# Sample value products in two runs, first weight rounding on VectorE, and a last step without GpSimd, in an eight-core encoder layer

## The diff under test

Five things are edited. The sample's value products are taken out of each k and are run for four k at once, after k = 3 and after k = 7; the count w_used goes up by 2 at each run, where it went up by 1 after every odd k. VectorE rounds the first half tile of value weights, which ScalarE did. In the last step VectorE scales all eight output tiles; tiles 4 to 7 are then added by TensorE, as products with the identity that accumulate in PSUM, and copied out by ScalarE; tiles 0 to 3 are added by VectorE; GpSimd has no part. The output goes in three stores instead of four.

```diff
-Y_PIECES, Y_POOL = ((0, 2), (2, 4), (4, 5)), (5, 8)
+Y_TENSOR, Y_VECTOR = ((4, 6), (6, 8)), ((0, 4),)
...
+            sp.wait_ge(y_copied, 1)
+            store_y(*Y_TENSOR[0])
+            for n, piece in enumerate(Y_VECTOR):
                 sp.wait_ge(y_put, n + 1)
+                store_y(*piece)
...
-            def sample_values(k):
-                pe.wait_ge(sample_gained, k + 1)
-                for j in range(PAIRS):
...
+            def sample_values(ks):
+                pe.wait_ge(sample_gained, ks[-1] + 1)
+                for k in ks:
+                    w = w_raw[slot_of(W_V + k // 2)]
+                    for j in range(PAIRS):
...
-                pe.wait_ge(wv_high, k + 1)
+                pe.wait_ge(wv_high if k else wv_first_high, max(k, 1))
...
-                if not last:
-                    sample_values(k)
...
-                if last:
-                    mm = sample_values(k)
-                if k % 2:
-                    mm.then_inc(w_used, 1)
+                if k % 4 == 3:
+                    sample_values(range(k - 3, k + 1)).then_inc(w_used, 2)
...
+            pe.wait_ge(ple_put, 4)
+            for n, (lo, hi) in enumerate(Y_TENSOR):
+                pe.matmul(ps[:, Y_BANK[n], 0:(hi - lo) * OWN], ident[:, :], xa[:, lo:hi, :], start=True, stop=False)
+            for n, (lo, hi) in enumerate(Y_TENSOR):
+                pe.wait_ge(y_scaled, n + 1)
+                pe.matmul(ps[:, Y_BANK[n], 0:(hi - lo) * OWN], ident[:, :], yg[:, lo:hi, :], start=False, stop=True).then_inc(y_mm, 1)
...
-                if k != 1:
+                if k > 1:
                     split_values()
...
-            act.wait_ge(y_put_pool, 1)
-            act.dma_start(y_t[:, slice(*Y_POOL), :], xb[:, slice(*Y_POOL), :]).then_inc(y_out, 16)
+            for n, (lo, hi) in enumerate(Y_TENSOR):
+                act.wait_ge(y_mm, n + 1)
+                copy(xb[:, lo:hi, :], in_bank(Y_BANK[n], hi - lo)).then_inc(y_copied, 1)
+            act.wait_ge(y_copied, 2)
+            act.dma_start(y_t[:, lo:hi, :], xb[:, lo:hi, :]).then_inc(y_out, 16)
...
+                    dve.wait_ge(first_half_in, 16)
+                    dve.tensor_copy(w_part[s + 1][:, 0:D_ATTN], w_raw[s][:, 0:D_ATTN]).then_inc(wv_first_high, 1)
...
-            normed_sum(xb, xa, yg, Y_PIECES, y_put)
+            for lo, hi in Y_TENSOR + ((0, Y_TENSOR[0][0]),):
+                mul(yg[:, lo:hi, :], yg[:, lo:hi, :], over_tiles(rs[:, :], hi - lo)).then_inc(y_scaled, 1)
+            dve.wait_ge(y_scaled, 3)
+            for lo, hi in Y_VECTOR:
+                add(xb[:, lo:hi, :], xa[:, lo:hi, :], yg[:, lo:hi, :]).then_inc(y_put, 1)
...
-            mul(yg[:, last, :], yg[:, last, :], over_tiles(rs[:, :], Y_POOL[1] - Y_POOL[0])).then_inc(y_scaled_pool, 1)
-            pool.wait_ge(y_scaled_pool, 1)
-            add(xb[:, last, :], xa[:, last, :], yg[:, last, :]).then_inc(y_put_pool, 1)
```

More of the change, by code:

```diff
@@ L249, in build @@
         const_made, qs_zero, bias_s_zero = sem("const_made"), sem("qs_zero"), sem("bias_s_zero")
+        wv_first_high = sem("wv_first_high")
         wv_high, wv_low, wk_high, wk_low, w_used = sem("wv_high"), sem("wv_low"), sem("wk_high"), sem("wk_low"), sem("w_used")
@@ L265, in build @@
         gains_made, x_gained, scaled, g_put, n_sq, n_sum = sem("gains_made"), sem("x_gained"), sem("scaled"), sem("g_put"), sem("n_sq"), sem("n_sum")
-        x1_scaled, x1_put, x2_put, y_put = sem("x1_scaled"), sem("x1_put"), sem("x2_put"), sem("y_put")
-        y_scaled_pool, y_put_pool, last_sq = sem("y_scaled_pool"), sem("y_put_pool"), sem("last_sq")
+        x1_scaled, x1_put, x2_put, y_scaled, y_put = sem("x1_scaled"), sem("x1_put"), sem("x2_put"), sem("y_scaled"), sem("y_put")
+        y_mm, y_copied, last_sq = sem("y_mm"), sem("y_copied"), sem("last_sq")
         ple_mm, ple_put = sem("ple_mm"), sem("ple_put")
@@ L315, in build @@
         SUM_BANK = 4
+        Y_BANK = (2, 3)
         def set_end(i, g):
@@ L403, in _, with store_y @@
                 load(r)
-            for n, (lo, hi) in enumerate(Y_PIECES):
+            def store_y(lo, hi):
+                sp.dma_start(y_t[:, lo:hi, :], xb[:, lo:hi, :]).then_inc(y_out, 16)
+            sp.wait_ge(y_copied, 1)
+            store_y(*Y_TENSOR[0])
+            for n, piece in enumerate(Y_VECTOR):
                 sp.wait_ge(y_put, n + 1)
-                sp.dma_start(y_t[:, lo:hi, :], xb[:, lo:hi, :]).then_inc(y_out, 16)
-            sp.wait_ge(y_out, 16 * (len(Y_PIECES) + 1))
+                store_y(*piece)
+            sp.wait_ge(y_out, 16 * (len(Y_TENSOR) + len(Y_VECTOR)))
             sp.wait_ge(k_out, 32 * PAIRS)
@@ L427, in token_tile @@
                 return slice(C_KEYS + P * t, C_KEYS + P * (t + 1))
-            def sample_values(k):
-                pe.wait_ge(sample_gained, k + 1)
-                for j in range(PAIRS):
-                    dims = slice(D_ATTN * (k % 2) + P * j, D_ATTN * (k % 2) + P * (j + 1))
-                    mm = pe.matmul(ps[quarter_rows(j), KEY_TILES, 0:P], xg_s[:, k, :], w_raw[slot_of(W_V + k // 2)][:, dims], start=(k == 0), stop=(k == KT - 1))
+            def sample_values(ks):
[3 more added lines that the diff above has]
+                    for j in range(PAIRS):
+                        c = D_ATTN * (k % 2) + P * j
+                        mm = pe.matmul(ps[quarter_rows(j), KEY_TILES, 0:P], xg_s[:, k, :], w[:, c:c + P], start=(k == 0), stop=(k == KT - 1))
                 return mm
@@ L794, in split_values @@
                 def split_values():
-                    act.wait_ge(first_half_in if k == 0 else raw_in[slot_of(r)], 16)
+                    act.wait_ge(raw_in[slot_of(r)], 16)
                     copy(w_part[slot_of(r) + 1][:, half], w_raw[slot_of(r)][:, half]).then_inc(wv_high, 1)
-                if k != 1:
+                if k > 1:
                     split_values()
@@ L952, in split_values @@
                     half = slice(D_ATTN * (k % 2), D_ATTN * (k % 2 + 1))
-                    dve.wait_ge(wv_high, k + 1)
+                    dve.wait_ge(wv_high if k else wv_first_high, max(k, 1))
                     sub(wv_part[:, k, :], w_raw[s][:, half], w_part[s + 1][:, half]).then_inc(wv_low, 1)
@@ L958, in _ @@
                     lo = FIRST_X
+                    s = slot_of(W_V)
+                    dve.wait_ge(first_half_in, 16)
+                    dve.tensor_copy(w_part[s + 1][:, 0:D_ATTN], w_raw[s][:, 0:D_ATTN]).then_inc(wv_first_high, 1)
                     dve.wait_ge(x_first, 1)
@@ L1212, in _ @@
                 add(xb[:, h, :], xa[:, h, :], yg[:, h, :]).then_inc(x1_put, 1)
-            last = slice(*Y_POOL)
-            pool.wait_ge(post_y, 12)
-            pool.wait_ge(norm_inv, 4)
-            mul(yg[:, last, :], yg[:, last, :], over_tiles(rs[:, :], Y_POOL[1] - Y_POOL[0])).then_inc(y_scaled_pool, 1)
-            pool.wait_ge(y_scaled_pool, 1)
-            add(xb[:, last, :], xa[:, last, :], yg[:, last, :]).then_inc(y_put_pool, 1)
 def layout_tables(core):
```

## The program it belongs to

```
def trunk_layer(x, p, mixer, ...):
    h = rmsnorm(x, g_mix_pre)
    q, k, v, u = split(einsum("btd,de->bte", h, w_in))        # 1024 -> 4 * 512
    attn, pool, state = mixer(q, k, v, u)                     # chunk-band attention, causal pooling
    x = x + rmsnorm(concat([attn, pool]) @ w_out, g_mix_post)
    ff = square(relu(rmsnorm(x, g_ff_pre) @ w_ff1)) @ w_ff2   # 1024 -> 4096 -> 1024
    x = x + rmsnorm(ff, g_ff_post)
    ple = sigmoid(x @ w_ple_gate) * (p @ w_ple)
    return x + rmsnorm(ple, g_ple_post), state
# x_prompt (1, 1024, 1024), x_sample (1, 32, 1024), float32; caches of 512 keys and values
```

## Baseline

| what | value |
|---|---|
| time, median of 3 runs | 270.09 us (269.25 to 312.33) |
| time of the profiled execution | 269.85 us |
| span of its slowest core | 268.0 us |
| TensorE products busy | 257.4 us (96%) |
| VectorE, ScalarE, GpSimd busy | 82.5, 65.7, 27.7 us |
| mean granted TensorE clock of the cores | 0.988 to 0.994 |
| read from HBM, per core | 60.30 MB |
| share of DMA time busy, 26 to 28 us, 30 to 32 us, 34 to 36 us | 1.01, 0.15, 0.89 |
| wait of SyncE's loads for the value products (L478) | 14.4 us in 3 waits |

### One profiled run, no edit

The page is one execution under the profiler, slowest core; times in us unless marked ns, Lnnn a source line. Parts: engine busy times, 40 slices in busy tenths (PEclk is TensorE's granted clock), DMA queues, the critical chain, the costliest instruction groups (busy, mean ns, idle before and its releaser), DMA issues.

```text
span 268.0 us, 4829 instructions; the slowest of 8 cores (266.8 to 268.0 us)
## 1 busy us (share of the span) xinstructions
PE 257.4 (96%) x2089; PEld 240.9 (90%) x2089; DVE 82.5 (31%) x181; ACT 65.7 (25%) x126; POOL 27.7 (10%) x42
## 2 busy tenths in 40 slices
PE   7999999999999999999999999999999999999980
PEld 7677779999989888998999999999999999998970
DVE  1599426015444425019114111110000000206156
ACT  5596116013314334322112111110000000003150
POOL 3153000000910000110700000000000000000003
PEclk9999999999999999999999999999999999999995
DMA  6999599985745739999999999999999994000002
GB/s 147 255 313 282 158 237 283 304 299 163 184 98 179 209 68 274 298 320 342 324 345 336 296 310 332 343 323 338 334 309 312 345 322 163 4 0 2 0 0 81
DMA packets 21956, 61.87 MB, mean 231 GB/s; under 512 B 4112, under 2 KB 6672, under 8 KB 21680
## 3 DMA queue, kind: packets, MB, share of 16 engines
q1 hardware_dynamic: 21648, 61.34, 73.2%
q10 hardware_dynamic: 288, 0.23, 0.3%
HBM read 60.30 MB, written 1.26 MB: 230 GB/s over the span
## 4 chain that ended last, share of the span: by engine, by line
PE 92%; DVE 3%; DMA 1%; ACT 1%; issue 0%; DVEq 0%; ACTq 0%
PE ps L630 33%; PE ps L757 21%; PE ps L508 6%; PE ps L415 4%; PE ps L475 4%; PE ps L417 4%; PE ps L416 4%; PE ps L469 4%; PE ps L478 3%; PE ps L537 2%; PE ps L567 2%; PE ps L552 1%; DMA vec<-vecs 1%; DVE rs L1092 1%; PE ps L434 1%; PE ps L695 1%
## 5 line engine op out<-in xcount | busy, mean ns | idle before, releaser
L630 PE MATMUL ps<-xg,w_raw 128*128 128x132 f32 x512 | 58.0, 276 | 0.4 <-DVE xg L942 0.4
L630 PEld LDWEIGHTS ps<-xg,w_raw 128*128 128x128 f32 x512 | 57.7, 190 | 0.6 <-DVE xg L942 0.6
L757 PE MATMUL ps<-hid,w_raw 128*128 128x132 f32 x512 | 57.8, 276 | 0.0
L757 PEld LDWEIGHTS ps<-hid,w_raw 128*128 128x128 f32 x512 | 57.7, 190 | 0.0
L415 PE MATMUL ps<-xs,w_part 128*128 128x336 f32 x64 | 21.2, 331 | 0.0
L417 PE MATMUL ps<-xs,w_part 128*128 128x336 f32 x64 | 20.3, 317 | 0.0
L416 PE MATMUL ps<-xs,w_part 128*128 128x336 f32 x64 | 20.2, 316 | 0.0
L1153 POOL TENSOR_TENSOR yg<-yg,rs 128x528 f32<-128x528 f32 (+1 forms) x3 | 3.8, 1271 | 141.9 <-DVE rs L1092 128.6
L889 ACT ACTIVATE sq<-ps 128x396 f32<-128x396 f32 (+1 forms) x8 | 3.1, 391 | 61.3 <-PE ps L757 55.4
L1126 DVE SCALAR_TENSOR_TENSOR hr<-ps,rf 128x264 f32<-128x264 f32 x16 | 6.7, 432 | 35.5 <-PE ps L630 35.3
L508 PE MATMUL ps<-xg_own,w_raw 128*128 128x132 f32 (+1 forms) x128 | 16.3, 289 | 0.0
(11 more groups left out here) (124 smaller groups left out, 279.0 us busy)
## 6 DMA issues: line engine op xcount, KB each, us to landing
w_raw<-w_stream SPq DMA_DIRECT2D x97, 512.0 KB, 15.6
bias<-bias_p SPq DMA_DIRECT2D x8, 320.0 KB, 4.5
x_raw<-x_t SPq DMA_DIRECT2D x7, 346.0 KB, 10.2
kc<-cache_k SPq DMA_DIRECT2D x1, 1024.0 KB, 8.8
vc<-cache_v SPq DMA_DIRECT2D x1, 1024.0 KB, 13.3
xa<-x_t SPq DMA_DIRECT2D x1, 528.0 KB, 16.1
w_raw<-w_stream SPq DMA_DIRECT2D x2, 256.0 KB, 5.4
inv<-inv_n SPq DMA_DIRECT2D x1, 296.0 KB, 13.7
```

The lines of the kernel that those rows point to most:

```text
L630: mm = pe.matmul(out, w[:, k, :], right(k), start=(first and k == ks[0]), stop=(last and k == ks[-1]), skip_group_check=shared)
L757: mm = pe.matmul(out_at(1, m), w[:, k, :], hid[:, f, :], start=(f == 0), stop=(f == FT - 1))
```

## Measured

New time over old: 1.0202, so slower.

The changed kernel takes 275.75 us (275.11 to 293.08, 6 runs) where the kernel before takes 270.07 us: ratio 1.0202, 95% interval 1.0154 to 1.025. The change makes the kernel slower by about 2%; whether by more or less than 2% is open, as the interval lies on both sides of that line. The profiled execution took 276.2 us; the span of its slowest core, core 5, is 274.2 us.

The account below looks back on a forecast made before the run. The prediction took TensorE, busy 96% of the span, to bound the kernel. Its sum was 269.9 + 4.8 (later scores) - 1.0 (last step) = 273.7 us; it predicted 273.6 us, range 270.2 to 276.6 us.

Parts of the forecast that it names:

- within 2%: Whole kernel: time within 2% of the kernel before, chance 0.79; slower by over 2% had 0.18, faster by over 2% 0.03.
- The delay of the queue: SyncE's loads: third query tile leaves 7.0 us later, fourth lands near 56.7 us, TensorE waits some 4.7 us.
- the later start of the attention scores: After the query and u products: the scores should start about 4.8 us later than before.
- late u and key tiles: Ahead of the scores: u tiles and next two key tiles, with their splitting, also come late; no size given.
- The gain of the runs: Sample value products on TensorE: two runs of four, about 1.3 us each, replace eight blocks of 0.55 us; 1.8 us saved.
- The first rounding on VectorE: Start of the value products: first weights rounded by VectorE start TensorE some 0.3 us earlier.
- The last step: End of the kernel: VectorE finishes near 264.6 us, the TensorE and ScalarE branch near 265.0 us; 1.0 us saved.
- The strongest way to be not slower: SyncE's queue: faster transfers or another finishing order, TensorE never waits, gains alone give 266.8 us; no chance of its own.

## Review

### Why the prediction was right, and where it was off

The prediction gave 273.6 us, with a range from 270.2 to 276.6 us, and within 2% as the likeliest case. The measured 275.75 us lies in the range, 2.15 us above the point. Its ratio of 1.0202 is at the 2% line itself, so the measurement doesn't say on which side of it the change falls.

**Main cause.** The change moves the count by which TensorE frees weight slots from every odd input tile to tile 3 and tile 7. SyncE issues its loads in one fixed order, and one load in it, the third query tile, needs the count 3. It now waits until tile 7 is done, at about 41 us on the slowest core instead of 32 us. The 2 MB of key and value caches and seven small tables stand behind it, and behind these the fourth query tile, which lands at 58.4 us; TensorE has run out of work at 53.6 us. With this count moved and nothing else changed, the kernel before took 278.0 us beside 269.91 us: 8.1 us. With the count left to step and the sample products in four runs, all else of the change kept, it took 268.26 us, 1.7 us less than before. With the hold kept and only the caches and small tables put ahead of the held load, it took 267.43 us, 2.5 us less than before. The parts add up, with either measure of the gains: -2.5 + 8.1 = +5.6 us or -1.7 + 8.1 = +6.4 us, and the change measured +5.7 us.

**The delay of the queue** came as forecast. The prediction had the third query tile's load leave at 39.1 us and the fourth query tile land near 56.7 us, with a wait of 4.7 us. The eight cores had landings from 54.9 to 58.4 us and waits from 3.2 to 6.1 us, 4.8 us on the slowest. That the fourth tile lands behind the caches is what the Trainium skill, "DMA: Bandwidth & Descriptors", section "Queues, rings and completion order", leads one to expect: on each DMA engine the descriptors of a ring are consumed in ring order. The trace agrees: the second cache landed at 53.4 us and the tile, issued at 47.57 us, at 58.4 us, 10.8 us after its issue, where a load issued at 40.7 us into an empty queue took 5.1 us.

**The step that was mis-sized** is the later start of the attention scores, put at 4.8 us. It was 5.7 us in the median of the eight cores (71.8 against 66.1 us) and 7.0 us on the slowest, which sets the time. The 4.8 us were not added up either. With the landing forecast for 56.7 us, the products of the fourth query tile would start about 2.6 us later than before; the other 2.2 us were put down to late u and key tiles, without a figure. In the changed kernel these products started 3.1 us later in the median and 4.4 us later on the slowest core (58.4 against 54.0 us), and no core waited for a u or key tile between them and the scores. The rest was TensorE's clock, for which the sum had no term. After 4.8 us without work the granted clock was 0.50, the 1.2 GHz level, and 80 products took 13.44 us on the slowest core and 13.3 us in the median, where they took 10.87 us on every core of the kernel before. That makes 3.1 + 2.5 = 5.6 us in the median and 4.4 + 2.6 = 7.0 us on the slowest core. That the forecast came so near is in part luck: a term without a figure stood where the clock's 2.5 us were missing.

The Trainium skill, "TensorE: Matmul & The Clock Gate", section "HAM oscillation — how this bites in real kernels", describes the clock's part: a long wait for a DMA throttles TensorE, and the work after it starts cold. The trace agrees, with the 0.50.

Had the clock stayed up, the late tiles would have taken part of that place. With the wait filled by 22 idle products between the third and the fourth query tile, the 80 products took 10.87 to 11.51 us, but cores now waited for u tiles, for the splitting of key tiles and for the scaling of the u tiles, and the scores started at 71.1 us in the median instead of 71.8 us. The kernel took 277.39 us with 22 such products and 274.18 us with 18, 1.6 us more and 1.6 us less than the changed kernel, measured in other rounds. The median core took 271.5 and 270.9 us instead of 272.4 us. How much the clock costs at the end is therefore not settled; the spans of the median cores make it about 1 us, by estimate.

**The gain of the runs** was sized right and arrived unevenly. Four tiles' sample products took 1.01 us and the slower return 0.19 us, 1.20 us instead of four times 0.55 us: 2.0 us saved in two runs, where 1.8 us was predicted. Together with the earlier start told below, the value products ended 1.9 us earlier in the median of the cores (38.7 against 40.6 us). On the slowest core it was 0.5 us: TensorE reached the second input tile sooner and waited there 1.9 us for its weights, whose load landed at 10.4 us; from 12 to 16 us its granted clock was then 0.57 and 0.58, and the tile's second and third group of five products took 2.13 and 1.68 us where the next tile's took 1.17 and 1.16 us, 1.5 us more.

**The first rounding on VectorE** started TensorE sooner, as forecast: the rounding took 0.43 us (0.63 us on ScalarE before), and the first large products began at 5.05 instead of 5.5 us in the median, where 0.3 us was forecast. Part of it is lost again at the second input tile: seven of the eight cores waited there 0.4 to 1.9 us for its weights (six cores, 0.4 to 1.4 us, in the kernel before), and it began 0.7 us earlier in the median (10.4 against 11.2 us), though 0.45 us and one sample block of 0.55 us had been taken out ahead of it. No run had the rounding alone.

**The last step** saves 0.8 us where 1.0 us was predicted, by the stretch from the first scores to the end (201.4 and 200.6 us). With the old last step and the moved count it was 201.5 us again. The predicted 1.0 us did not follow from its own times: additions that end at 265.0 instead of 265.5 us, on the later of the two branches, are 0.5 us. Counted from the start of the last norm's reciprocal, the additions were over after 3.16 us instead of 4.33 us, 1.2 us sooner, and 0.4 us of that did not reach the end of the span.

The strongest way to be not slower was that the queue catches up by itself and the gains stand alone, at 266.8 us. It did not catch up on any of the eight cores. What the gains are worth without the wait, the kernel with the caches ahead of the held load shows: 267.43 us. The gains of 2.5 us were real; the order of the queue cost 8.1 us, over three times as much.

### What to carry to other kernels

When an increment of a semaphore is merged or moved, list every wait on it with the value it needs, not the instruction that it was meant for: a step from 0 to 2 to 4 makes each waiter for 3 a waiter for 4. On a queue that issues in order, price such a wait by all that stands behind it and by when that is needed, and look in the trace for the stretch in which the DMA then stands idle. The repair may be free: put loads that depend on nothing ahead of the one that waits.

When a forecast puts a wait of some microseconds on a TensorE that never waited before, add what the work behind it loses at the lower clock, and then check what else that work would have waited for. Here 80 products of 10.87 us took 12.71 to 14.00 us.

### What was not expected of the hardware

The granted clock fell to half after 3.2 us without work just as after 6.1 us: on the core with the shortest wait it was 0.52 from 56 to 58 us, behind a wait of 3.2 us, and its 80 products took 12.71 us. On the slowest core, which waited 4.8 us, it was still 1.00 on average up to 54 us and 0.83 from 54 to 58 us, so it fell before the work came back. Even the wait of 1.9 us in the value products, after 1.00 from 6 to 12 us, was followed by a clock near half on that core, as the stretches of this slowest core show (us; busy us and instructions of TensorE's products, TensorE's weight loads, VectorE, ScalarE and GpSimd; granted clock; DMA share; GB/s):

```profile
10.00:12.00 2.00, 0.94 (x4) 0.81 (x5) 1.44 (x3) 1.30 (x2) 0.00 (x0) 1.00 0.93 231
12.00:14.00 2.00, 2.00 (x7) 1.56 (x6) 0.84 (x2) 1.15 (x2) 0.45 (x1) 0.57 1.06 355
14.00:16.00 2.00, 2.00 (x7) 1.54 (x6) 1.61 (x3) 2.00 (x4) 1.30 (x1) 0.58 0.93 294
```

The slowest core of the kernel with the caches ahead of the held load shows the same: a wait of 2.1 us at this place, then a clock of 0.69, 0.50 and 0.95 in the three stretches from 12 to 18 us. On the core shown, the 1.9 us of waiting for weights that had not landed yet were followed by 1.5 us lost in the ten products at the low clock.
